# Sharing buffers between the first two stages of a transformer layer, and loading the next stage's operands before a border

**Profiler page.** The page is one execution under the profiler, slowest core; times in us unless marked ns, Lnnn a source line. Parts: engine busy times, 40 slices in busy tenths (PEclk is TensorE's granted clock), DMA queues, the critical chain, the costliest instruction groups (busy, mean ns, idle before and its releaser), DMA issues. The chain is left out here.

```text
span 2363.6 us, 37176 instructions; the slowest of 8 cores (2311.9 to 2363.6 us)
## 1 busy us (share of the span) xinstructions
PE 2100.8 (89%) x12039; PEld 1099.5 (47%) x12039; DVE 1234.0 (52%) x2367; ACT 735.9 (31%) x1956; POOL 200.1 (8%) x221
## 2 busy tenths in 40 slices
PE   4699999999158887788877999999999999999998
PEld 2244444444025444344433455555555555555553
DVE  2144433343147877688843635555555555555556
ACT  2345555454157766576710310000000000000000
POOL 0100000000101121121110010100100000000000
PEclk9899999999579999899988999999999999999999
DMA  9988889884999698689579073463474464364343
GB/s 205 166 205 157 171 167 173 152 161 79 101 133 121 99 117 85 69 116 97 97 166 160 1 112 54 70 92 54 63 98 55 57 101 59 54 97 65 54 72 152
DMA packets 369947, 254.54 MB, mean 108 GB/s; under 512 B 212064, under 2 KB 345568, under 8 KB 364064
## 3 DMA queue, kind: packets, MB, share of 16 engines
q0 software_dynamic: 169888, 119.55, 38.8%
q1 hardware_dynamic: 199872, 132.62, 31.8%
HBM read 297.66 MB, written 47.53 MB: 146 GB/s over the span
## 5 line engine op out<-in xcount | busy, mean ns | idle before, releaser
L1338 DVE TENSOR_TENSOR x<-x,pD 128x512 f32<-128x512 f32 x748 | 457.4, 680 | 1.0 <-PE pD L1232 1.0
L468 PE MATMUL pKV<-wA,hnT 128*128 128x512 bf16 (+1 forms) x1584 | 350.5, 381 | 9.0 <-DMA wA<-w_in 7.9
L1195 PE MATMUL pGU<-mix,big 128*128 128x364 bf16 (+1 forms) x2112 | 346.1, 317 | 0.7 <-DVE big L1329 0.7
L1279 ACT ACTIVATE big<-pGU 128x364 f32<-128x364 f32 x132 | 62.3, 473 | 896.3 <-PE pGU L1195 896.2
L1232 PE MATMUL pD<-big 128*128 128x512 bf16 x1408 | 337.8, 379 | 0.7
L1329 DVE TENSOR_TENSOR big<-pGU,big 128x364 bf16<-128x364 f32 x132 | 70.6, 535 | 466.4 <-PE pGU L1206 462.0
L1195 PEld LDWEIGHTS pGU<-mix,big 128*128 128x128 bf16 x2112 | 204.5, 98 | 138.0 <-issue 9.3
L805 PE MATMUL pX<-hTo,big 128*128 128x390 bf16 (+1 forms) x1152 | 234.6, 323 | 32.9 <-DMA big<-w_in 26.1
L468 PEld LDWEIGHTS pKV<-wA,hnT 128*128 128x128 bf16 (+1 forms) x1584 | 156.1, 99 | 198.5 <-issue 15.1
L1232 PEld LDWEIGHTS pD<-big 128*128 128x128 bf16 x1408 | 127.5, 97 | 174.7 <-issue 77.3
L396 DVE SCALAR_TENSOR_TENSOR kbf<-pKV,rk,gkb 128x128 bf16<-128x128 f32 (+1 forms) x264 | 74.1, 343 | 224.7 <-ACT rk L344 224.2
(11 more groups left out here) (148 smaller groups left out, 2059.8 us busy)
## 6 DMA issues: line engine op xcount, KB each, us to landing
xb<-x_ctx SPq DMA_DIRECT2D x32, 1024.0 KB, 7.5
big<-w_gate POOLq DMA_DIRECT2D x22, 1024.0 KB, 13.2
big<-w_down POOLq DMA_DIRECT2D x22, 1024.0 KB, 8.1
big<-w_in POOLq DMA_DIRECT2D x24, 512.0 KB, 16.5
wu<-w_up POOLq DMA_DIRECT2D x11, 1024.0 KB, 19.6
big<-w_up POOLq DMA_DIRECT2D x11, 1024.0 KB, 19.8
k_keep<-kbf SPq DMA_DIRECT2D x32, 256.0 KB, 7.6
v_keep<-vst SPq DMA_DIRECT2D x16, 512.0 KB, 12.8
```

The source lines that it names most:

```text
L468: ins = pe.matmul(pKV[use % 6][:R, :], lhsT=lhsT, rhs=w[wi][:, kc, :], start=kc == 0, stop=kc == 15)
L1195: ins = pe.matmul(pGt[b][:, :n], lhsT=wg[wi][:, kc, f * 128:(f + 1) * 128], rhs=mix[:, kc, T0:T0 + n], start=kc == 0, stop=kc == 15)
L1338: dve.tensor_tensor(out=xs, in0=xs, in1=pD[c % 4][:, :], op=ALU.add).then_inc(s_x, 1)
```

**Timings so far.**

| what | before |
|---|---|
| median of three runs | 2366.72 us |
| the profiled execution, its own time | 2365.14 us |
| its span, slowest core (core 4) | 2363.6 us |
| span of the other cores | 2311.9 to 2359.9 us |
| TensorE busy | 2100.8 us (89%) |
| VectorE / ScalarE / GpSimd busy | 1234.0 / 735.9 / 200.1 us |
| PE busy, 0 to 120 us | 101.6 us |
| PE busy, 120 to 590 us (rest of stage_a) | 464.9 us |
| PE busy, 590 to 680 us | 20.3 us |
| PE busy, 680 to 1200 us (rest of stage_mix) | 417.6 us |
| PE busy, 1200 to 1275 us | 55.1 us |
| PE busy, 1275 to 1375 us | 95.0 us |
| mean granted TensorE clock | 0.961 |

**Task.**

```python
def hybrid_layer(x, k_past, v_past, conv_past, ...):
    hn = rmsnorm(x, g_norm1)
    proj = hn @ w_in                                   # 2048 -> 6 x 1024
    q, k, v, gb, gc, hc = jnp.split(proj, ...)
    q = rmsnorm(q per head, g_q); k = rmsnorm(k per head, g_k)
    o_attn = stick_breaking_blocks(q, [k_past; k], [v_past; v])   # 8 heads x 128, strictly causal
    u = gc * hc
    conv = w0 * padded[t] + w1 * padded[t + 1] + w2 * padded[t + 2]   # padded = [conv_past; u]
    o_conv = gb * conv
    mix = [rmsnorm(o_attn, g_attn_out), rmsnorm(o_conv, g_conv_out)]
    x = x + mix @ w_out
    h2 = rmsnorm(x, g_norm2)
    return x + (silu(h2 @ w_gate) * (h2 @ w_up)) @ w_down
```

**Change tried.** Buffers are laid over each other across the stages. big2 (48 KB in each partition) now lives through the whole kernel: three w_in pieces in stage_a, the frames of the convolution and some small tiles of stage_mix in their gaps, w_out pieces and feed-forward buffers in stage_tail. The two input buffers xb of stage_a are the first two of the three half-head buffers, and a sum of stage_mix shares its memory with v32. Loads of stage_mix are issued in stage_a: both halves of head 0, two of three frame tiles, four convolution weights and the casts of two blocks of cached keys. Block 32 is projected in the order k, q, v. The convolution's matmuls begin at unit 2 instead of 18. The weighted scores wt have two buffers instead of three. The w_out pieces 1 and 2 are loaded in stage_mix, behind the convolution. In stage_tail the normalized rows hn have two buffers and are turned by DMA, not by TensorE with copies by ScalarE and VectorE. The mask of the new frames is stored once and read with a broadcast.

```diff
             big = sb("big", [128, 12288], BF, esM)
+            big2 = sb("big2", [128, 24576], BF, esM)
+                xk = sb("xk", [128, 8192], BF, esQ)
+                late = sb("late", [128, NOWN], F32, esQ)
+                ahead = dict(kv=[sem(f"kv{i}") for i in range(3)], h=[sem(f"hl{i}") for i in range(3)], wc=[sem(f"wc{i}") for i in range(4)],
+                             ck=[sem("ck0"), sem("ck1")])
...
+def half_head(xk, other, i):
+    t = xk[:, (1 - i) * 4096:(2 - i) * 4096] if i < 2 else other[:, :]
+    return t[:, 0:2048], t[:, 2048:4096].rearrange("p (b c) -> p b c", c=256)
+TILES = ((0, 390), (390, 390), (780, 324))
+def frames_of(big2, ti):
+    n = TILES[ti][1]
+    return big2[:, ti * 8192:ti * 8192 + 16 * n].rearrange("p (k t) -> p k t", t=n)
+def conv_weights(big, i):
+    return big[:, i * 2048:(i + 1) * 2048].rearrange("p (k n) -> p k n", n=128)
...
-        w = [big[:, 0:8192].rearrange("p (k n) -> p k n", n=512)] + [sb(f"wA{i}", [128, 16, 512], BF, es) for i in range(1, 4)]
+        w = [big[:, 0:8192].rearrange("p (k n) -> p k n", n=512)] + [big2[:, i * 8192:(i + 1) * 8192].rearrange("p (k n) -> p k n", n=512)
+                                                                              for i in range(3)]
...
-        xb = [sb(f"xb{i}", [128, D], F32, es) for i in range(2)]
+        xb = [xk[:, i * 4096:(i + 1) * 4096].bitcast(F32) for i in range(2)]
...
-        k32 = sb("k32", [128, 1024], F32, es); v32 = sb("v32", [128, 1024], F32, es)
+        k32 = sb("k32", [128, 1024], F32, es); v32 = late[:, 0:1024]
...
         for bi in range(WAVE, NB):
-            steps += [(bi, kind) for kind in kinds + (("q0", "q1") if queries(bi) else ())]
+            if bi == SMP:
+                steps += [(bi, kind) for kind in ("k0", "k1", "q0", "q1", "v0", "v1")]
+            else:
+                steps += [(bi, kind) for kind in kinds + (("q0", "q1") if queries(bi) else ())]
...
-                    if bi < SMP and i2 == 1:
+                    if i2 == 1:
                         P = bi // 2
                         sp.wait_ge(s_v, v_of[bi])
                         sp.dma_start(out=vd[:, :, P, :], in_=vst[P % 2][:, :, :, :].rearrange("p h m c -> p h (m c)")
                                      ).then_inc(s_vs[P % 2], 16)
-                    if bi == SMP:
-                        turned(sp, bi)
-                        sp.dma_start(out=d["h_keep"][:, :, 1040:NCV], in_=hnT[bi % 3][:, :, :64]).then_inc(s_hs[0], 16)
                     if queries(bi):
-                        c0 = (bi // 4) * 128
-                        sp.wait_ge(s_kn, kn_of[bi, "q1"])
-                        sp.dma_start_transpose(out=qT[:, :, c0:c0 + rows(bi)], in_=qbf[:rows(bi), :]).then_inc(s_qT, 16)
+                        turn_queries(bi)
+                def load_head(hf):
+                    k, v = half_head(xk, None, hf)
+                    sp.dma_start_transpose(out=k.unsqueeze(1), in_=d["k_keep"][hf * 2048:(hf + 1) * 2048, 0:128]).then_inc(ahead["kv"][hf], 16)
+                    sp.dma_start(out=v, in_=d["v_keep"][0, :, hf * 8:(hf + 1) * 8, :]).then_inc(ahead["kv"][hf], 16)
+                def load_frames(ti, kind):
+                    T0, n = TILES[ti]
+                    sp.wait_ge(s_mm, use_of[SMP, kind] + 1)
+                    sp.dma_start(out=frames_of(big2, ti), in_=d["h_keep"][:, :, T0:T0 + n]).then_inc(ahead["h"][ti], 16)
 
...
-                    store(bi - 1)
+                    if bi == SMP:
+                        sp.wait_ge(s_hn, SMP)
+                        load_head(0)
+                        turned(sp, SMP)
+                        sp.dma_start(out=d["h_keep"][:, :, 1040:NCV], in_=hnT[SMP % 3][:, :, :64]).then_inc(s_hs[0], 16)
+                    if bi < NB:
+                        store(bi - 1)
+                sp.wait_ge(s_kn, kn_of[SMP, "k1"])
+                sp.wait_ge(s_z, 1)
+                sp.dma_start_transpose(out=knew[:, :, :64], in_=kbf[SMP % 3][:64, :]).then_inc(s_kT, 16)
+                sp.dma_start(out=d["k_s"][:, :], in_=k32[:64, :]).then_inc(s_ko, 16)
+                load_frames(0, "k1")
+                turn_queries(SMP)
+                for sm, n in ((s_ks[0], 11), (s_ks[1], 11), (s_ks[2], 10), (s_vs[0], 8), (s_vs[1], 8)):
+                    sp.wait_ge(sm, 16 * n)
+                load_head(1)
+                load_frames(1, "v0")
+                sp.wait_ge(s_v, v_of[SMP])
+                sp.dma_start(out=d["v_s"][:, :], in_=v32[:64, :]).then_inc(s_vo, 16)
                 sp.wait_ge(s_cn, 16 * len(consts))
                 sp.wait_ge(s_kT, 16)
                 sp.wait_ge(s_qT, 16 * n_q)
-                for i in range(3):
-                    sp.wait_ge(s_ks[i], 16 * (11 if i < 2 else 10))
                 sp.wait_ge(s_ko, 16 * n_o)
-                sp.wait_ge(s_vo, 16 * n_o)
-                for i2 in range(2):
-                    sp.wait_ge(s_vs[i2], 16 * 8)
-                    sp.wait_ge(s_hs[i2], 16 * (5 if i2 == 0 else 4))
+                sp.wait_ge(s_hs[0], 80)
+                sp.wait_ge(s_hs[1], 64)
 
...
                         pool.dma_start(out=w[i][:, half * 8:(half + 1) * 8, :],
                                        in_=w_in_v[:, half * 8:(half + 1) * 8, c0:c0 + 512]).then_inc(s_w[i][half], 16)
+                ck_rows = [slice((15 - c) * 256, (16 - c) * 256) for c in range(2)]
                 pool.memset(knew[:], 0.0).then_inc(s_z, 1)
                 pool.memset(vnew[:], 0.0).then_inc(s_z, 1)
+                        if i == 2:
+                            pool.dma_start(out=d["ck_keep"][ck_rows[m], :], in_=d["ck"][ck_rows[m], :]).then_inc(ahead["ck"][m], 16)
...
+                pool.wait_ge(s_mm, use_of[SMP, "k0"] + 1)
+                for q in range(4):
+                    c0 = 3072 + 1024 * (1, 2, 0)[q % 3] + (q // 3) * 128
+                    pool.dma_start(out=conv_weights(big, q), in_=w_in_v[:, :, c0:c0 + 128]).then_inc(ahead["wc"][q], 16)
...
-        kTh = [sb(f"kTh{i}", [128, 2048], BF, es) for i in range(3)]
-        Vh = [sb(f"Vh{i}", [128, 8, 256], BF, es) for i in range(3)]
-        hTo = sb("hTo", [128, 16, NCV], BF, es)
-        wc = [big[:, i * 2048:(i + 1) * 2048].rearrange("p (k n) -> p k n", n=128) for i in range(4)]
+        xk2 = sb("xk2", [128, 4096], BF, es)
+        kTh = [half_head(xk, xk2, i)[0] for i in range(3)]
+        Vh = [half_head(xk, xk2, i)[1] for i in range(3)]
+        hTo = [frames_of(big2, ti) for ti in range(3)]
+        wc = [conv_weights(big, i) for i in range(4)]
+        def rest_of(ti, at, n):
+            a = ti * 8192 + 16 * TILES[ti][1] + 2 * at
+            return big2[:, a:a + 2 * n].bitcast(F32)
 
         kTs = [big[:, 8192 + i * 2048:8192 + (i + 1) * 2048].rearrange("p (m h t) -> p m h t", m=2, t=128) for i in range(2)]
         vst = [sb(f"vstc{i}", [128, 2, 1024], BF, es) for i in range(2)]
-        oS = sb("oS", [128, 512], F32, es); tS = sb("tS", [128, 512], F32, es)
+        oS = rest_of(2, 0, 512); tS = rest_of(2, 512, 512)
         Fs = sb("Fs", [128, 512], F32, es); Gs = sb("Gs", [128, 512], F32, es)
-        c32 = sb("c32", [128, 390], F32, es)
-        u32 = [sb(f"u32{i}", [128, 390], F32, es) for i in range(2)]
-        t1 = sb("t1", [128, 384], F32, es)
-        oc32 = [sb(f"oc32{i}", [128, 384], F32, es) for i in range(2)]
...
-            if it >= 18 and units[it]['h'] is not None:
+            if it >= 2 and units[it]['h'] is not None:
                 fill[it] = min({0: 8, 128: 7, 256: 6, 384: 4}[units[it]['c0']], 1152 - n)
...
-                load_half(0, 0)
-                for ti, (T0, n) in enumerate(tiles):
-                    sp.dma_start(out=hTo[:, :, T0:T0 + n], in_=d["h_keep"][:, :, T0:T0 + n]).then_inc(s_h[ti], 16)
-                    if ti == 0:
-                        load_half(0, 1)
+                T0, n = tiles[2]
+                sp.dma_start(out=hTo[2], in_=d["h_keep"][:, :, T0:T0 + n]).then_inc(s_h[2], 16)
                 load_half(1, 0)
...
-                for q in range(4):
-                    load_w(q)
-                cast_keys(0)
-                cast_keys(1)
-                load_values(0)
-                load_values(1)
...
-                    for c in range(2, 16):
-                        if smp_unit[c] - 28 == it:
+                    for c in range(16):
+                        if c < 2 and it == 6:
+                            load_values(c)
+                        if c >= 2 and smp_unit[c] - 28 == it:
                             cast_keys(c)
-                        if smp_unit[c - 2] + 4 == it:
+                        if c >= 2 and smp_unit[c - 2] + 4 == it:
                             load_values(c)
                     if it == done[71] + 1:
 
                         pool.wait_ge(s_G, 72)
-                        pool.dma_start(out=big[:, 0:8192].rearrange("p (k n) -> p k n", n=512),
-                                       in_=d["w_out"].rearrange("(kc p) n -> p kc n", p=128)[:, :, 0:512]).then_inc(s_wo[0], 16)
```

(104 more changed lines are left out.)

47 lines of the change are left out of this document (23 added, 24 removed).

**After the run.** New time over old: 0.9653, so faster.

| | before | after |
|---|---|---|
| median of the runs | 2367.54 us | 2286.32 us |
| ratio to before | 1 | 0.9653, 95% interval 0.9625 to 0.9681 |
| profiled execution, its own time | 2365.14 us | 2282.40 us |
| span of the slowest core | 2363.6 us (core 4) | 2280.3 us (core 0) |
| spans of the other cores | 2311.9 to 2359.9 us | 2241.0 to 2273.4 us |

The kernel is 3.5% faster: 81 us.

A forecast was written before the change was run, and what follows sets the result against it. The prediction took TensorE to be bounded by waits for data at two stage borders. It summed 47 + 20 + 14 = 81 us, less some 4 us for colliding transfers, to 2290 us, range 2262 to 2325.

The forecast's parts named there:

- The first wait shrinks to about 4 us: At the first stage border: issuing the first half head one to two blocks earlier shrinks the 29.6 us wait to about 4 us.
- Unit 8 starts near 620 us, 47 us earlier: In attention: the second half head, loaded from near 578 us, lets unit 8 start near 620 instead of 667 us.
- The convolution's other matmuls only move, worth nothing: In attention: convolution matmuls not filling the early wait only move from late units to early ones, worth nothing in the sum.
- The early loads are the largest term, 47 us less a few: At the first border: half heads issued in the first stage let unit 8 start 47 us earlier, the sum's largest term.
- w_out pieces, 20 us: At the second border: the second w_out piece, loaded behind the convolution, is there; its 18.2 us wait and slow matmuls go, 20 us less.
- The turns, 14 us: Nine turns of the normalized rows leave TensorE, worth 14 us; by DMA, at 3.8 us each, they should hide between blocks.
- Transfers that collide, 4 us: Deduction from the summed gain: some 4 us lost to transfers that collide.

**Why the prediction was right in its sum and wrong in some of its steps.**

The kernel took 2286.3 us, where 2290 was forecast: 81 us less than before. The main cause is that TensorE waits less for data, at two places. Of 75.8 us (mean end over the cores) 41.0 us are in the gap between the first two stages and in attention, 32.0 us in the output projection and the feed-forward part. In attention TensorE's waits on DMA fell from 56.4 to 22.8 us: for half heads from 29.6 to 16.4, for the convolution's weights from 22.3 to 6.4, for cached keys from 4.5 to nothing. In the projection a wait of 9.8 to 19.5 us for w_out is gone, and so are the nine turns.

Four parts were taken back one at a time. By the mean of the cores' spans over all runs the kernel became longer by 19.4 us with all loads of attention late, 20.2 with the convolution at unit 18, 16.1 with the w_out pieces late and 16.6 with the turns on TensorE: 72.3 us in all, of the 71.3 by which that mean fell (from 2337.9 to 2266.6). The forecast had the first at 47 us and the second at nothing, so that its sum came out is in part luck.

**The first wait shrinks to about 4 us: failed.** The forecast had the loads as its cause alone. The gap was 25.2 us and is 22.0 us, mean over the cores. The loads do start earlier, but now the first stage can't be left: after TensorE's last matmul SyncE still issues turning DMAs. The last turn of queries took it 10.0 us, where the same turn took 1.2 us before, and the turn of a half head's keys 8.5. Why, was shown: with the convolution's four weight pieces loaded later, and the convolution at unit 18, the query turn is back at 1.2 to 1.8 us on all cores and the gap at 9.0 us, with the half heads still early. The early weight loads, not the early half heads, held the queue. It did not pay, though: attention grew by 23.2 us in that kernel, with a new wait for cached keys of 10.6 to 27.6 us. The Trainium skill ("DMA: Bandwidth & Descriptors", section "Issuing engines are not separate DMA queues") says that DMAs of all issuing engines run interleaved on the same 16 DMA engines. The runs agree in this much, that loads on GpSimd's queue stretched SyncE's. It also calls the time to initiate a DMA usually small beside the DMA itself; here the turn took 10.0 us to issue of 19.4 until it landed, and the measurement decides.

**Unit 8 starts near 620 us, 47 us earlier: right on the slowest core.** It was 618.2 against 666.8 us there, and the wait of 39.7 us in front of it is gone. But the size holds for that core: over all cores the waits for half heads inside attention were 29.6 us before, from 12.0 to 48.0, and 16.4 us of such waits stand at later units now.

**The convolution's other matmuls only move, worth nothing: failed, and this was the largest step.** With the convolution back at unit 18 and all else as changed, the kernel was 20.2 us longer by the mean span of all runs, 28.6 us by the ends of the profiled executions. Of the latter 10.3 us were at the stage's exit, where all engines waited until the w_out loads behind the convolution had landed; begun at unit 2, the convolution ends early enough for them. Another 18.0 us were in attention, 14 of them waits on DMA: the weight loads are bound to the convolution's progress, and 16 units later they fall on the loads of half heads and cached values. The forecast looked at what TensorE has to do, and not at when its pace sets transfers off. That these are coincidences was tested once: with the casts of cached keys moved by eight units attention fell by 14.1 us (the mean span by 7.9), though it was the wait for half heads that went, not that for weights as expected.

**The early loads are the largest term, 47 us less a few: too large.** The four combinations, as the mean end of the profiled executions and, in brackets, the mean span of all runs:

| | convolution at 18 | convolution at 2 |
|---|---|---|
| all loads late | 2289.0 us (2301.4) | 2277.2 us (2286.0) |
| loads early | 2281.8 us (2286.8) | 2253.2 us (2266.6) |

By all runs the early loads give 14.6 us with the convolution at 18 and 19.4 with it at 2, the early convolution 15.4 and 20.2, both together 34.8. That the two help each other is suggested by the profiled executions (7.2 and 11.8 alone, 35.8 together) but not shown: by all runs 14.6 and 15.4 add up to 30.0 of the 34.8, and the rest is within what runs differ. Each has a cost that the forecast left out. Without early loads the convolution at unit 2 waits 11 to 25 us for its frames, ahead of attention; without the early convolution part of the time won is lost at later loads and at the exit.

**w_out pieces, 20 us: about right.** With the two pieces loaded late again that stretch was 16.9 us longer on the mean, the wait itself 10.3 to 18.3 us by core, and the eight matmuls after it took 3.48 us instead of 1.89. The granted clock fell with the wait: before the change it was 0.50 of full speed from 1250 to 1255 us, while TensorE stood idle, 0.56 in the next 5 us with the first matmuls, and 1.00 again from 1260; in the changed kernel it was 1.00 from 1200 us on. The Trainium skill ("TensorE: Matmul & The Clock Gate", section "Part 1: The HAM clock gate") has these two levels, 1.2 and 2.4 GHz; the traces agree, with matmuls nearly twice as long after a wait.

**The turns, 14 us: right.** Back on TensorE they cost 12.6 us in the projection and 2.4 us behind it. By DMA they land in 3.7 us, while blocks come 7 us apart.

**Transfers that collide, 4 us: too simple.** Collisions went both ways. A new wait of 4 to 23 us stands at unit 35, when the convolution's fifth to seventh weight pieces (issued at 649 to 656 us), two casts (657) and the half head (665) meet. In return the waits for convolution weights fell from 22.3 to 6.4 us.

Left open: 3.0 us at the first stage's end and the 7.4 us by which attention is shorter with all loads late and the convolution at 18 than before the change. No run separated them from the differences between cores. The two wt buffers, the mask's broadcast and the order of block 32 were not tried alone; whatever they are worth is inside these terms. That the DMA engines' load at the exit is what the engines wait for is read from the traces, not tested.

**What to carry to other kernels.**

Loads that are issued when a compute queue reaches a point move with that queue's pace. Whoever moves work should list which transfers it sets off, and what else is issued within the next 20 us. A load issued before a stage border is free only if the issuing engine is through by then and the loads behind it are not needed sooner; here one saving of 13 us came back as 23 us of attention. And before two changes are said to need each other, compare more than one execution of each kernel: one each gave 7 and 12 us apart against 36 together, three each gave 15 and 15 against 35.

**What the runs showed of the hardware.**

Issuing a turning DMA keeps SyncE's queue busy for a time that depends on what else moves: the turn of the last block's queries took 1.2 us with the convolution's weights out of the way and 10.0 us beside them. Half a head's keys took from 1.8 us to 24.0 us where loads were issued early, 12.9 us for instance beside weight loads on GpSimd's queue, and up to 42.9 and 48.2 us in the two kernels in which everything was issued at the start of attention.

A stage's exit came when GpSimd's own loads had landed, though no instruction of the stage waited for them: 14.5 us after the last engine had finished, on one core of the kernel with the convolution at unit 18. In the four kernels with the convolution there the next stage's first matmul came 1.3 to 2.2 us after the DMA engines fell idle, on all cores.
